# Gate sums of the first attention: from selector products on TensorE to a broadcast through main memory

## Chip, cores and metric

The kernel is one program on one core of a Trainium2 chip. The metric is the device time of that core in microseconds, from one launch to its end; the median of three runs stands for a kernel. One more execution is taken by the hardware profiler, and the rows below come from that one. Lines such as L1019 are lines of the kernel's source.

## The reference, cut to what matters

The reference runs two small transformer blocks of two layers each over 256 tokens of width 1024: an attention with forget gates ("fox"), a latent attention, a gated linear attention, a short convolution, and a feed-forward part after each of them. Only the first attention is touched. It has 16 heads of 64 columns, and its logits carry a sum over a gate:

```python
f_logit = proj[..., 3 * FOX_WIDTH:] + b_f            # one column per head
cum = jnp.cumsum(jax.nn.log_sigmoid(f_logit), axis=1)
s = jnp.einsum('bqhd,bkhd->bhqk', q_blk, k) * scale
logits = s + c_blk[..., None] - c_keys[:, :, None, :]
logits = jnp.where(kpos[None, :] <= qpos[:, None], logits, -jnp.inf)
p = jax.nn.softmax(logits, axis=-1)
```

The term of the query is the same for a whole row and drops out of the softmax, so a kernel needs only to subtract, for each head, one value per key: 16 heads x 256 keys, the same for all query rows.

## The kernel before

Every weight matrix is used in a split form: ScalarE rounds a half chunk of 128 columns to a short float (`w_hi`, L1344), VectorE subtracts that from the raw weights (`w_lo`, L1753), and TensorE makes three products per 128 rows (L782 to L784). SP loads raw chunks of 1 MB into four slots, two half chunks each; a slot is loaded again when VectorE has split the first half of the next chunk. The splits run three halves ahead of TensorE, in four halves of `w_hi` and `w_lo`. All order is written out by hand: each engine has its own instruction list, and semaphores hold it where it needs another's result.

The first attention is a loop over steps `s` that TensorE, ScalarE and VectorE each go through in their own list. Steps 0 to 15 make the projections of queries and keys, one half chunk of 128 columns per step (24 products, about 2.7 us); steps 16 to 23 make the values. The attention follows with a lag of 8 steps (`FOX_LAG`): at the even steps from 8 to 22 TensorE makes the scores of two heads (`fox_scores`), at each step from 8 to 23 VectorE takes one head's maxima (`maxima`), and ScalarE makes its exponentials (`exps`, L1488). VectorE then scales the probabilities by their sums (`norm_probs`), TensorE transposes them, ScalarE copies them out, and from step 18 TensorE multiplies them with the values.

The scores of head e of a pair (e = 0, 1) lie in the PSUM bank `score[e]`: 128 columns for the first query tile, which sees the first 128 keys only, and 256 for the second. Queries and keys of the two heads lie in the two halves of the partitions, so the two heads' products of 64 rows stand on two halves of the array. There are two banks only, and the next pair's scores overwrite them. So `fox_scores(h)` waits until both heads before have gone through their maxima (`logits_ready`), and for the first pair until the gate's sums are there (`cum_ready`, `sel_ready`).

The gate's sums are made on 16 partitions, one per head, in steps 4 to 6: VectorE and ScalarE take turns for the log-sigmoid, and a scan on VectorE (L2017) sums it over the tokens into `f_exp` [16 x 256]. Four more VectorE instructions (L2023, L2026) write it, divided by the scale and split in two short floats, into four groups of rows of `f_cum`; one more (L2002) spreads the constant `pick` to a selector `f_sel` of 128 columns per head. In the scores, a product of `f_sel` with `f_cum` (L1019) adds the head's sums to every row of the bank, on top of queries times keys (L1015).

In the maxima, one VectorE instruction per query tile (L1942, L1944) adds the causal mask, writes the logits and gives each row's maximum; a third (L1950) makes the negative, scaled maximum for the exponentials. `f_cum` also serves TensorE as something to multiply while the first weights arrive (L1052).

POOL has nothing to do in this attention. Its list begins with the sums of squares for the next norm (`straight("ffn0")`), which wait for the attention's output projection.

Of the kernel before, what the change touches and what calls it, by code (L numbers as in the profile page):

```python
# [25 lines left out]
F32 = mybir.dt.float32  # L26
F32R = mybir.dt.float32r
U32 = mybir.dt.uint32
ALU = mybir.AluOpType
# [3 lines left out]
P = 128  # L33
T = 256
# [4 lines left out]
FOX_H, FOX_DH = 16, 64  # L39
# [7 lines left out]
FOX_SCALE = FOX_DH ** -0.5  # L47
# [78 lines left out]
def build(nc, io):  # L126
    ctx = ExitStack()
    with ctx:
# [18 lines left out]
        def sem(name):  # L147
            return ctx.enter_context(nc.semaphore(name))
# [38 lines left out]
        f_probT = sb("f_probT", [P, FOX_T, 384])  # L187
        f_sel = sb("f_sel", [P, FOX_H, P], F32R)
        f_cum = sb("f_cum", [P, T], F32R)
# [144 lines left out]
        key_done = sem("key_done")  # L334
        cum_ready = sem("cum_ready")
        half_turned = [sem(f"half_turned{n}") for n in range(5)]
        rope_step = sem("rope_step")
        rope_cos = sem("rope_cos")
        rope_sin = sem("rope_sin")
        sel_ready = sem("sel_ready")  # L340
        gla_pe = sem("gla_pe")
# [306 lines left out]
        def _(pool):  # L648
# [28 lines left out]
            def gate(stage):  # L677
# [20 lines left out]
                with pool.Fori(0, 5) as i:  # L698
                    for t in (2, 4):
                        pair(t, i)  # L700

            straight("ffn0", dve_evac, DE["FO"])
            zero("mix1")
# [54 lines left out]
        def _(pe):  # L758
# [244 lines left out]
            def fox_scores(h):  # L1003

                stage, n = fox_qk(4 * (h // 4) + 2 + h // 2 % 2)
                pe.wait_ge(dve_evac, DE[stage] + n + 1)
                if h == 0:
                    pe.wait_ge(cum_ready, 4)
                    pe.wait_ge(sel_ready, 1)
                else:  # L1010
                    pe.wait_ge(logits_ready, 2 * (h - 1) + 2)
                for q, cols, keys in ((0, slice(0, 128), 128), (1, slice(128, 384), 256)):
                    for e in range(2):
                        r = slice(64 * e, 64 * e + 64)
                        nc.tensor.matmul(score[e][:, cols], f_q[r, h // 2, q * P:(q + 1) * P], f_k[r, h // 2, 0:keys],  # L1015
                                         start=True, stop=False)
                    for e in range(2):
                        r = slice(64 * e, 64 * e + 64)
                        last = nc.tensor.matmul(score[e][:, cols], f_sel[r, h + e, :], f_cum[r, 0:keys], start=False, stop=True)  # L1019
                        if q:  # L1020
                            last.then_inc(scores_done, 1)
# [723 lines left out]
        def _(dve):  # L1745
# [191 lines left out]

            def maxima(n, base, logit, rmax, nmax, scale):
                g = base + n
                dve.wait_ge(scores_done, g + 1)  # L1940
                s = score[n % 2]
                nc.vector.tensor_tensor_reduce(logit[:, n % 2, 0:128], s[:, 0:128], mask[:, 128:256], 1.0, -3.0e38, ALU.add,  # L1942
                                               ALU.max, rmax[:, n % 2, 0:1]).then_inc(logits_ready, 1)
                nc.vector.tensor_tensor_reduce(logit[:, n % 2, 128:384], s[:, 128:384], mask, 1.0, -3.0e38, ALU.add,  # L1944
                                               ALU.max, rmax[:, n % 2, 1:2]).then_inc(logits_ready, 1)
                dve.wait_ge(logits_ready, 2 * g + 2)
                if scale is None:
                    nc.vector.tensor_tensor(nmax[:, n % 2, :], rmax[:, n % 2, :], q_scale[:, 1, :], ALU.mult).then_inc(negmax_ready, 1)
                else:
                    nc.vector.tensor_scalar(nmax[:, n % 2, :], rmax[:, n % 2, :], -scale, None, ALU.mult).then_inc(negmax_ready, 1)  # L1950
# [29 lines left out]
            for s in range(27):  # L1980
# [13 lines left out]
                if s == 3:  # L1994
# [4 lines left out]
                    nc.vector.tensor_tensor(vec[:, VEC["final1_sq"]:VEC["final1_sq"] + KD], first, first, ALU.mult).then_inc(gains_ready, 1)  # L1999
                if s == 5:  # L2000
                    dve.wait_ge(con_landed, 16)
                    nc.vector.tensor_copy(f_sel[:], pick.unsqueeze(2).broadcast_to([P, FOX_H, P])).then_inc(sel_ready, 1)  # L2002
                if s == 4:
# [15 lines left out]
                if s == 6:  # L2019
                    dve.wait_ge(idle_zero, 1)  # L2020
                    dve.wait_ge(gate_step, 7)
                    for row in (0, 64):
                        nc.vector.tensor_scalar(f_cum[row:row + 16, :], f_exp[:], 1.0 / FOX_SCALE, None, ALU.mult).then_inc(cum_ready, 1)  # L2023
                    dve.wait_ge(cum_ready, 1)
                    for row in (32, 96):
                        nc.vector.scalar_tensor_tensor(out=f_cum[row:row + 16, :], in0=f_exp[:], scalar=1.0 / FOX_SCALE,  # L2026
                                                       in1=f_cum[0:16, :].bitcast(F32), op0=ALU.mult,
                                                       op1=ALU.subtract).then_inc(cum_ready, 1)
                if s < 16:
# [8 lines left out]
                if FOX_LAG <= s < 24:  # L2038
                    maxima(s - FOX_LAG, 0, f_logit, row_max, neg_max, FOX_SCALE)
                if FOX_LAG + 1 <= s < 24:  # L2040
# [305 lines left out]
```

## Time and profile before

| | |
|---|---|
| median of 3 runs | 1117.34 us (1117.2 to 1117.8) |
| the profiled execution: its own time | 1117.06 us |
| its span, first to last instruction | 1115.3 us |
| TensorE busy | 1109.2 us, 99% |
| VectorE busy | 851.9 us, 76% |
| ScalarE busy | 664.5 us, 60% |
| POOL busy | 252.9 us, 23% |
| moved by DMA | 203.02 MB, 182 GB/s |

Busy times are unions of an engine's instructions, and TensorE's instructions overlap: a product of 256 columns shows as 276 ns, while the next one starts about 0.11 us later. For what a group of products costs, their starts and the chain of waits are the better measure. Times of rows are microseconds from the start of the span; the second number of a row in order of time is the instruction's own length, over all of them where several were merged. A transfer's time is from its issue to its landing. An engine's idle time stands in brackets, with the engine and the instruction that ended it.

### The profile page before, as it was taken

The page shows a single profiled execution, that of the slowest core. Times are in us where ns is not written, and L with a number is a line of the kernel's source. Part 1 is how long each engine was busy: PE and PEld are TensorE (multiplying, and loading weights), DVE is VectorE, ACT ScalarE, POOL GpSimd, SP SyncE. Part 2 cuts the span into 40 slices and gives each one's busy share as a digit, 9 for nine tenths or more (in the row PEclk, how much of TensorE's full clock was granted, in tenths as well). Part 3 has the DMA queues.
Part 4 walks back from the last instruction along what each step waited for, and adds up shares of the span by engine and source line. Part 5 has one row for each costly group of instructions (what it writes and reads, how often), then busy time and mean ns, then how long its engine had stood idle before and what let it go on. Part 6 is the DMA issues. An engine that isn't in the chain of part 4 may idle for free.

```text
span 1115.3 us, 26109 instructions
## 1 busy us (share of the span) xinstructions
PE 1109.2 (99%) x9634; PEld 1093.9 (98%) x9634; DVE 851.9 (76%) x1373; ACT 664.5 (60%) x1113; POOL 252.9 (23%) x248
## 2 busy tenths in 40 slices
PE   9999999999999999999999999999999999999998
PEld 9999999999998999999999999999999999999998
DVE  7866877666686977756577699999658888999854
ACT  7666666545577656644466566666455456666544
POOL 0002300001140500011200364544211034444421
PEclk9999999999999999999999999999999999999999
DMA  9533755555652765565464455654666565655461
GB/s 336 191 130 114 227 188 188 190 196 179 170 180 77 223 193 188 178 202 193 150 195 146 152 188 166 205 196 141 207 205 226 173 216 169 201 200 179 150 213 62
DMA packets 206799, 203.02 MB, mean 182 GB/s; under 512 B 9824, under 2 KB 204896, under 8 KB 206736
## 3 DMA queue, kind: packets, MB, share of 16 engines
q1 hardware_dynamic: 206592, 201.90, 56.0%
q8 instruction: 42, 0.69, 0.3%
q10 hardware_dynamic: 144, 0.26, 0.1%
q14 instruction: 21, 0.17, 0.0%
HBM read 201.10 MB, written 1.05 MB: 181 GB/s over the span
## 4 chain that ended last, share of the span: by engine, by line
PE 99%; DVE 0%; issue 0%; ACT 0%; DVEq 0%
PE gemm L782 29%; PE gemm L784 29%; PE gemm L783 29%; PE gemm L814 2%; PE gemm L815 1%; PE gemm L816 1%; PE gemm L791 1%; PE gemm L793 1%; PE gemm L792 1%; PE score L1015 1%; PE gemm L1027 1%; PE score L1147 0%; PE misc L1052 0%; PE misc L844 0%; PE gemm L1163 0%; PE score L1235 0%
## 5 line engine op out<-in xcount | busy, mean ns | idle before, releaser
L1753 DVE TENSOR_TENSOR w_lo<-w_raw,w_hi 128x1024 fp32r<-128x1024 f32 (+2 forms) x401 | 478.9, 1200 | 140.7 <-ACT w_hi L1344 138.8
L1344 ACT CAST w_hi<-w_raw 128x1024 fp32r<-128x1024 f32 (+2 forms) x401 | 400.4, 1004 | 141.8 <-PE gemm L784 136.4
L782 PE MATMUL gemm<-act_a,w_hi 128*128 128x256 f32 (+1 forms) x1688 | 466.6, 276 | 0.0
L784 PE MATMUL gemm<-act_a,w_lo 128*128 128x256 f32 (+1 forms) x1688 | 464.6, 275 | 0.0
L783 PE MATMUL gemm<-act_a,w_hi 128*128 128x256 f32 (+1 forms) x1688 | 464.5, 275 | 0.0
L782 PEld LDWEIGHTS gemm<-act_a,w_hi 128*128 128x128 f32 (+1 forms) x1688 | 316.2, 187 | 2.1 <-issue 1.8
L783 PEld LDWEIGHTS gemm<-act_a,w_hi 128*128 128x128 f32 (+1 forms) x1688 | 316.2, 187 | 0.3
L784 PEld LDWEIGHTS gemm<-act_a,w_lo 128*128 128x128 f32 (+1 forms) x1688 | 316.1, 187 | 0.2
L782 PE MATMUL gemm<-hid,w_hi 128*128 128x256 f32 x864 | 238.2, 276 | 0.0
L784 PE MATMUL gemm<-hid,w_lo 128*128 128x256 f32 x864 | 237.7, 275 | 0.0
L783 PE MATMUL gemm<-hid,w_hi 128*128 128x256 f32 x864 | 237.7, 275 | 0.0
L783 PEld LDWEIGHTS gemm<-hid,w_hi 128*128 128x128 f32 x864 | 162.2, 188 | 0.1
L782 PEld LDWEIGHTS gemm<-hid,w_hi 128*128 128x128 f32 x864 | 162.2, 188 | 0.1
L784 PEld LDWEIGHTS gemm<-hid,w_lo 128*128 128x128 f32 x864 | 162.2, 188 | 0.0
L661 POOL TENSOR_TENSOR sqt<-x 128x256 f32<-128x256 f32 x47 | 54.0, 1149 | 274.7 <-DVE x L1810 190.1
L684 POOL TENSOR_TENSOR tmp<-tmp,tmp 128x256 f32<-128x256 f32 x44 | 67.9, 1543 | 119.5 <-DVE tmp L1885 119.5
L1433 ACT ACTIVATE tmp<-tmp,vec 128x256 f32<-128x256 f32 x88 | 44.9, 511 | 77.7 <-DVE tmp L1870 72.6
L1394 ACT ACTIVATE tmp<-gemm 128x256 f32<-128x256 f32 x64 | 24.6, 384 | 59.3 <-PE gemm L784 59.3
L782 PE MATMUL gemm<-act_b,w_hi 128*128 128x256 f32 x216 | 59.6, 276 | 0.0
L784 PE MATMUL gemm<-act_b,w_lo 128*128 128x256 f32 x216 | 59.4, 275 | 0.0
L783 PE MATMUL gemm<-act_b,w_hi 128*128 128x256 f32 x216 | 59.4, 275 | 0.0
L1885 DVE SCALAR_TENSOR_TENSOR tmp<-tmp,vec,tmp 128x254 f32<-128x254 f32 x88 | 47.7, 542 | 12.7 <-DVE tmp L1882 1.8
(302 smaller groups left out, 1427.7 us busy)
## 6 DMA issues: line engine op xcount, KB each, us to landing
w_raw<-in_ffn_w_up SPq DMA_DIRECT2D x76, 1024.0 KB, 5.2
w_raw<-in_ffn_w_down SPq DMA_DIRECT2D x32, 1024.0 KB, 5.2
w_raw<-in_gla_w_in SPq DMA_DIRECT2D x12, 1024.0 KB, 5.1
w_raw<-in_ffn_w_down SPq DMA_DIRECT2D x16, 768.0 KB, 4.5
w_raw<-in_sc_w_in SPq DMA_DIRECT2D x12, 1024.0 KB, 5.2
w_raw<-in_fox_w_in SPq DMA_DIRECT2D x10, 1024.0 KB, 7.3
w_raw<-in_ffn_w_down SPq DMA_DIRECT2D x16, 640.0 KB, 4.2
w_raw<-in_fox_w_out SPq DMA_DIRECT2D x4, 1024.0 KB, 5.1
```

Of the source, the lines that this page charges most:

```text
L661: nc.gpsimd.tensor_tensor(sqt[:], tile, tile, ALU.mult).then_inc(pool_sq, 1)
L684: nc.gpsimd.tensor_tensor(y, y, tmp2[:, n % 2, :], ALU.mult).then_inc(gated_ready, 1)
L782: nc.tensor.matmul(ps, wh[:, k, cols], act[:, k0 + k, 0, :], start=start and k == 0, stop=False)
L783: nc.tensor.matmul(ps, wh[:, k, cols], act[:, k0 + k, 1, :], start=False, stop=False)
L784: last = nc.tensor.matmul(ps, wl[:, k, cols], act[:, k0 + k, 0, :], start=False, stop=stop and k == nk - 1)
L791: nc.tensor.matmul(ps, wh, act[:, k, 0, :], start=k == 0, stop=False)
L814: nc.tensor.matmul(ps, act[:, k, 0, tok], wh(k), start=k == 0, stop=False)
L1344: nc.scalar.copy(split_half(w_hi, nc_, nj), raw_half(nc_, nj)).then_inc(w_hi_ready, 1)
L1394: nc.scalar.activation(tmp[:, n % 4, :], bank_of(stage, n)[:, 0:T], ACT.Relu).then_inc(act_evac, 1)
L1433: nc.scalar.activation(tmp[:, n % 4, :], tmp2[:, 2 + n % 2, :], ACT.Copy, scale=w).then_inc(tap_ready, 1)
L1753: nc.vector.tensor_tensor(split_half(w_lo, nc_, nj), raw_half(nc_, nj), split_half(w_hi, nc_, nj).bitcast(F32), ALU.subtract).then_inc(w_l ...
L1885: nc.vector.scalar_tensor_tensor(out=y[:, 2:T], in0=u[:, 0:T - 2], scalar=w0, in1=y[:, 2:T], op0=ALU.mult, op1=ALU.add).then_inc(conv_done, 1)
```

## The change

The sums don't go through TensorE any more. VectorE scales `f_exp` in place (one instruction in step 6 in place of the four casts). POOL stores these 16 x 256 numbers to a tensor in main memory, waits until they are there, and reads them back for four heads at a time, each partition all four rows: 128 x 4 x 256 numbers, 512 KB. They land in `f_add`, which has room for two such groups, and 384 columns per head: 128 for the first query tile, 256 for the second. POOL then adds the triangular mask in two instructions of 128 x 512 numbers (one makes the first query tile's columns out of the keys' first half, one masks the second half in place). Groups 0 and 1 are read back at once, before the additions of either; groups 2 and 3 when the maxima of heads 0 to 3, and 4 to 7, are done. The maxima add a head's columns of `f_add` where they added the mask, and wait for its group (`add_ready`). The selector, its copy and its products go, and so do the waits of the first scores for them. `f_sel` had 8 KB per partition, `f_add` has 12.

```diff
@@ POOL's list, ahead of straight("ffn0")
+            pool.wait_ge(gate_step, 8)
+            pool.dma_start(io["cum"][:, :], f_exp[:]).then_inc(cum_stored, 16)
+            pool.wait_ge(cum_stored, 16)
+            pool.wait_ge(con_landed, 16)
+
+            def spread(g):
+                if g >= 2:
+                    pool.wait_ge(logits_ready, 8 * (g - 2) + 8)
+                rows = io["cum"][4 * g:4 * g + 4, :].unsqueeze(0).broadcast_to([P, 4, T])
+                pool.dma_start(f_add[:, g % 2, :, P:P + T], rows).then_inc(cum_spread[g], 16)
+
+            def masked(g):
+                tiles = f_add[:, g % 2].rearrange("p h (n t) -> p h n t", n=3)
+                below = mask[:, P:2 * P].unsqueeze(1).broadcast_to([P, 4, P])
+                pool.wait_ge(cum_spread[g], 16)
+                nc.gpsimd.tensor_tensor(tiles[:, :, 0, :], tiles[:, :, 1, :], below, ALU.add)
+                nc.gpsimd.tensor_tensor(tiles[:, :, 2, :], tiles[:, :, 2, :], below, ALU.add).then_inc(add_ready, 1)
+
+            spread(0)
+            spread(1)
+            masked(0)
+            masked(1)
+            for g in (2, 3):
+                spread(g)
+                masked(g)
             straight("ffn0", dve_evac, DE["FO"])
@@ TensorE, fox_scores
-                if h == 0:
-                    pe.wait_ge(cum_ready, 4)
-                    pe.wait_ge(sel_ready, 1)
-                else:
+                if h:
                     pe.wait_ge(logits_ready, 2 * (h - 1) + 2)
                 for q, cols, keys in ((0, slice(0, 128), 128), (1, slice(128, 384), 256)):
                     for e in range(2):
                         r = slice(64 * e, 64 * e + 64)
-                        nc.tensor.matmul(score[e][:, cols], f_q[r, h // 2, q * P:(q + 1) * P], f_k[r, h // 2, 0:keys],
-                                         start=True, stop=False)
-                    for e in range(2):
-                        r = slice(64 * e, 64 * e + 64)
-                        last = nc.tensor.matmul(score[e][:, cols], f_sel[r, h + e, :], f_cum[r, 0:keys], start=False, stop=True)
+                        last = nc.tensor.matmul(score[e][:, cols], f_q[r, h // 2, q * P:(q + 1) * P], f_k[r, h // 2, 0:keys],
+                                                start=True, stop=True)
@@ VectorE, maxima
-            def maxima(n, base, logit, rmax, nmax, scale):
+            def maxima(n, base, logit, rmax, nmax, scale, added=None):
...
+                own, both = (mask[:, 128:256], mask) if added is None else (added[:, 0:128], added[:, 128:384])
@@ VectorE, steps 5, 6 and 8 to 23
-                if s == 5:
-                    dve.wait_ge(con_landed, 16)
-                    nc.vector.tensor_copy(f_sel[:], pick.unsqueeze(2).broadcast_to([P, FOX_H, P])).then_inc(sel_ready, 1)
                 if s == 6:
-                    dve.wait_ge(idle_zero, 1)
                     dve.wait_ge(gate_step, 7)
-                    for row in (0, 64):
-                        nc.vector.tensor_scalar(f_cum[row:row + 16, :], f_exp[:], 1.0 / FOX_SCALE, None, ALU.mult).then_inc(cum_ready, 1)
-                    dve.wait_ge(cum_ready, 1)
-                    for row in (32, 96):
-                        nc.vector.scalar_tensor_tensor(out=f_cum[row:row + 16, :], in0=f_exp[:], scalar=1.0 / FOX_SCALE,
...
+                    nc.vector.tensor_scalar(f_exp[:], f_exp[:], 1.0 / FOX_SCALE, None, ALU.mult).then_inc(gate_step, 1)
+                    dve.wait_ge(con_landed, 16)
...
                 if FOX_LAG <= s < 24:
-                    maxima(s - FOX_LAG, 0, f_logit, row_max, neg_max, FOX_SCALE)
+                    h = s - FOX_LAG
+                    dve.wait_ge(add_ready, h // 4 + 1)
+                    maxima(h, 0, f_logit, row_max, neg_max, FOX_SCALE, f_add[:, h // 4 % 2, h % 4, :])
```

## Rows read from the trace of the kernel before

**Rows 1.** The page, the chain that ended last: share of the span by engine

```profile
PE 99%; DVE 0%; issue 0%; ACT 0%; DVEq 0%
```

**Rows 2.** TensorE in order of time, first pair: start, us, line, operation, count

```profile
34.65 0.31 PE L1019 MATMUL score<-f_cum,f_sel 64*128 64x128 f32 x2
34.79 0.65 PE L1015 MATMUL score<-f_k,f_q 64*128 64x256 f32 x4
35.09 0.47 PE L1019 MATMUL score<-f_cum,f_sel 64*128 64x256 f32 x2
35.49 0.39 PE L782 MATMUL gemm<-act_a,w_hi 128*128 128x256 f32 x1
```

**Rows 3.** Chain of waits, 34 to 42 us: start, us, what stands in it

```profile
34.90 0.06 PE score L1019 x2
...
35.44 0.12 PE score L1019 x2
...
41.25 0.42 PE score L1015 x4
```

**Rows 4.** VectorE in order of time; in brackets idle time before and its releaser

```profile
27.54 0.41 DVE L2013 SCALAR_TENSOR_TENSOR f_z<-f_z,f_exp 16x256 f32<-16x256 f32 x1
...
30.04 0.59 DVE L2023 TENSOR_SCALAR f_cum<-f_exp 16x256 fp32r<-16x256 f32 x2
...
35.59 0.29 DVE L1942 CUSTOM_DVE_ANT_0 f_logit<-score,con 128x128 f32<-128x128 f32 x1 [0.65 <-PE score L1019]
...
36.34 1.22 DVE L1753 TENSOR_TENSOR w_lo<-w_raw,w_hi 128x1024 fp32r<-128x1024 f32 x1
38.56 0.42 DVE L1931 TENSOR_TENSOR f_q<-gemm,rstd 128x256 f32<-128x256 f32 x1 [1.00 <-PE gemm L784]
...
39.11 0.42 DVE L1944 CUSTOM_DVE_ANT_0 f_logit<-score,con 128x256 f32<-128x256 f32 x1
...
46.16 0.42 DVE L1944 CUSTOM_DVE_ANT_0 f_logit<-score,con 128x256 f32<-128x256 f32 x1
...
64.77 0.29 DVE L1942 CUSTOM_DVE_ANT_0 f_logit<-score,con 128x128 f32<-128x128 f32 x1 [1.53 <-PE score L1019]
```

**Rows 5.** ScalarE in order of time: the gate's last step

```profile
26.77 0.42 ACT L1533 ACTIVATE f_exp<-f_exp 16x256 f32<-16x256 f32 x1
```

**Rows 6.** DMA issues by transfer: KB each, median us from issue to landing

```profile
w_raw<-in_mla_w_kv_b SPq DMA_DIRECT2D x4, 512.0 KB, 5.1
w_raw<-in_w_first SPq DMA_DIRECT2D x3, 512.0 KB, 6.0
...
x<-in_xP ACTq DMA_DIRECT2D x1, 256.0 KB, 3.1
g_bias<-in_gla_b_gate SPq DMA_DIRECT2D x1, 256.0 KB, 5.6
...
outP<-x SPq DMA_DIRECT2D x1, 128.0 KB, 1.9
```

**Rows 7.** SP's queue in order of time, 33 to 35 us

```profile
33.14 0.37 SPq L519 DMA_DIRECT2D w_raw<-in_fox_w_in  x1
```

**Rows 8.** Busy us of PE, PEld, DVE, ACT, POOL; granted clock, DMA share, GB/s

```profile
30.00:32.00 2.00, 2.00 (x20) 2.00 (x19) 1.88 (x7) 0.39 (x2) 0.00 (x0) 1.00 1.02 353
```

**Rows 9.** VectorE and POOL in order of time, 106 to 123 us

```profile
106.68 1.43 DVE L1753 TENSOR_TENSOR w_lo<-w_raw,w_hi 128x1024 fp32r<-128x1024 f32 x1
...
119.38 1.41 POOL L661 TENSOR_TENSOR sqt<-x 128x256 f32<-128x256 f32 x1
...
121.82 0.61 POOL L661 TENSOR_TENSOR sqt<-x 128x256 f32<-128x256 f32 x1
122.51 0.81 POOL L663 TENSOR_TENSOR ssq<-ssq,sqt 128x256 f32<-128x256 f32 x1
```

**Rows 10.** The same columns as rows 8, at the end of the span

```profile
1111.00:1112.00 1.00, 0.00 (x0) 0.00 (x0) 0.71 (x2) 0.64 (x1) 0.00 (x0) 1.00 0.39 130
...
1114.50:1115.30 0.80, 0.00 (x0) 0.00 (x0) 0.00 (x0) 0.00 (x0) 0.00 (x0) 0.80 0.00 0
```

More of the change, by code:

```diff
@@ L187, in build @@
         f_probT = sb("f_probT", [P, FOX_T, 384])
-        f_sel = sb("f_sel", [P, FOX_H, P], F32R)
+        f_add = sb("f_add", [P, 2, 4, 384])
         f_cum = sb("f_cum", [P, T], F32R)
@@ L334, in build @@
         key_done = sem("key_done")
-        cum_ready = sem("cum_ready")
+        cum_stored = sem("cum_stored")
+        cum_spread = [sem(f"cum_spread{n}") for n in range(FOX_H // 4)]
+        add_ready = sem("add_ready")
         half_turned = [sem(f"half_turned{n}") for n in range(5)]
@@ L339, in build @@
         rope_sin = sem("rope_sin")
-        sel_ready = sem("sel_ready")
         gla_pe = sem("gla_pe")
@@ L1941, in maxima @@
                 s = score[n % 2]
-                nc.vector.tensor_tensor_reduce(logit[:, n % 2, 0:128], s[:, 0:128], mask[:, 128:256], 1.0, -3.0e38, ALU.add,
+                own, both = (mask[:, 128:256], mask) if added is None else (added[:, 0:128], added[:, 128:384])
+                nc.vector.tensor_tensor_reduce(logit[:, n % 2, 0:128], s[:, 0:128], own, 1.0, -3.0e38, ALU.add,
                                                ALU.max, rmax[:, n % 2, 0:1]).then_inc(logits_ready, 1)
-                nc.vector.tensor_tensor_reduce(logit[:, n % 2, 128:384], s[:, 128:384], mask, 1.0, -3.0e38, ALU.add,
+                nc.vector.tensor_tensor_reduce(logit[:, n % 2, 128:384], s[:, 128:384], both, 1.0, -3.0e38, ALU.add,
                                                ALU.max, rmax[:, n % 2, 1:2]).then_inc(logits_ready, 1)
@@ L2019, in _ @@
                 if s == 6:
-                    dve.wait_ge(idle_zero, 1)
                     dve.wait_ge(gate_step, 7)
-                    for row in (0, 64):
-                        nc.vector.tensor_scalar(f_cum[row:row + 16, :], f_exp[:], 1.0 / FOX_SCALE, None, ALU.mult).then_inc(cum_ready, 1)
-                    dve.wait_ge(cum_ready, 1)
-                    for row in (32, 96):
-                        nc.vector.scalar_tensor_tensor(out=f_cum[row:row + 16, :], in0=f_exp[:], scalar=1.0 / FOX_SCALE,
-                                                       in1=f_cum[0:16, :].bitcast(F32), op0=ALU.mult,
-                                                       op1=ALU.subtract).then_inc(cum_ready, 1)
+                    nc.vector.tensor_scalar(f_exp[:], f_exp[:], 1.0 / FOX_SCALE, None, ALU.mult).then_inc(gate_step, 1)
+                    dve.wait_ge(con_landed, 16)
                 if s < 16:
@@ L2341 @@
           for name, v in arrays.items()}
+    io["cum"] = nc.dram_tensor("fox_cum", (FOX_H, T), F32, kind="Internal").ap()
     io["out"] = nc.dram_tensor("outP", (T, D), F32, kind="ExternalOutput").ap()
```

## The prediction

> **What bounds the kernel now.** I read the page's chain of waits first: of what ended last, TensorE has 99% of the span [rows 1], and what VectorE, ScalarE or a transfer holds up is next to nothing. So two rules hold: a microsecond taken out of TensorE's own instructions is a microsecond gained, and a microsecond for which TensorE stands still is lost for good, as it has nowhere else a gap to make it up. VectorE, ScalarE and POOL count only where they make TensorE wait. Next I read TensorE in order of time around the first pair of heads (34 to 36 us) and the chain there, for what the selector products cost; then VectorE in order of time from the gate's scan to the second pair's scores (27 to 42 us), for how late the mask sums may come; then the transfers, since two of them now stand on that path.
>
> **What goes.** Each of the 8 pairs loses four products: two of 128 and two of 256 columns. In the chain of the first pair they have 0.06 and 0.12 us [rows 3], 0.18 together, since the two halves of the array work side by side. By the starts, the first two push the following products from 34.65 to 34.79, 0.14 us [rows 2], and the other two stand 0.12 in the chain, 0.26 together. 8 x 0.18 = 1.44 and 8 x 0.26 = 2.08; I take 8 x 0.20 = 1.6 us. Far bound: the last start to the next ordinary product is 0.40 us (35.09 to 35.49), so 8 x 0.54 = 4.3 us; but whatever stands last in the block needs that time to drain, so I leave nearly all of it out. The lower bound is nothing, if weight loads that hide behind the selectors come into the open.
>
> On VectorE the selector copy and three of the four casts of the sums go. That gains nothing by itself: at step 8 VectorE waits 0.65 us for TensorE, and at step 9 1.00 us [rows 4]. The maxima read the tile of sums where they read the mask, same shape, 0.29 and 0.42 us; I cost that at nothing. The waits of the first scores on the casts and on the selector go; the casts began at 30.04 [rows 4], more than four microseconds before the first selector product at 34.65 [rows 2], so TensorE did not wait for them and nothing is gained.
>
> **What comes, as a chain of its own.** Before the maxima of head 0 there are now, one behind the other: scale the sums on VectorE, store 16 KB to main memory from POOL's queue, wait for it, read back 512 KB for heads 0 to 3, issue another 512 KB for heads 4 to 7, and two additions of 128x512 on POOL. POOL's queue is otherwise empty here (0.00 busy in [rows 8]; its old work waits for the attention's output), so what stands behind each wait is only this chain. Its steps:
>
> Start. ScalarE's last step of the gate ends at 26.77 + 0.42 = 27.19 [rows 5], and f_z started at 27.54 [rows 4]; with the selector copy gone it can start some 0.3 us earlier. The scaling takes the place of the first cast at 30.04, half of 0.59 us long. So it ends at 30.05 (30.33 if nothing moves).
>
> Store. No row shows a transfer issued by POOL. Nearest: 128 KB to main memory in 1.9 us when nothing else runs, and 256 KB in 5.6 us when issued into the stream of weights [rows 6]. The DMA engines are full from 30 to 32 us, share 1.02 [rows 8], so I take the nearer row in size and direction, 1.9, plus 0.8 for sharing: 2.7. It lands at 32.75.
>
> Spread. Bounds: 256 KB from an otherwise unused queue in 3.1 us, 512 KB in 6.0 us inside the first rush of loads; the same size later, 5.1 us [rows 6]. Here the second 512 KB is issued right behind, and a weight load runs at the same time: the one that SP issued at 33.14 [rows 7], which waits for a split on VectorE and comes somewhat earlier now, as that engine has three casts less to do before it. POOL can't add before it has issued the second transfer either. I take 5.1 + 0.5 = 5.6, and 0.2 us for two semaphores: 38.55.
>
> Additions. POOL's 128x256 operations take 0.61, 0.81 and 1.41 us [rows 9]; the long ones lie beside VectorE's weight splits. VectorE stands still here, waiting for this very result, so 0.81 per 256 columns: 4 x 0.81 = 3.2 (bounds 4 x 0.61 = 2.4 and 4 x 1.41 = 5.6). The sums with the mask are ready at A = 41.8.
>
> **How late may they come?** The maxima of head 0 started at 35.59 [rows 4]. VectorE's queue behind them holds: the end of head 0 (0.75 us), the split of step 11's weights (1.22), the scaling of step 9 and the maxima of head 1 (38.56 to 39.53, 0.97). TensorE's scores of heads 2 and 3 wait for all four, as they overwrite the same banks; with 0.1 for semaphores they can start at A + 3.05. POOL's second pair of additions runs meanwhile, and a split beside POOL takes 1.43 instead of 1.22 [rows 4, 9], so A + 3.25. They started at 41.25 in the chain [rows 3], now 0.2 earlier: 41.05. So TensorE waits A - 37.8: with A = 41.8, 4.0 us. ScalarE's exponentials of head 0 and its next weight cast, and SP's next weight load (which waits for the split) move by the same, but the weights of step 11 are split 1.3 us before the scores can start, and four raw slots hold those after it. After that every step has its old distances again, so the stall is paid once.
>
> The later groups: heads 8 to 11 may be read back when the maxima of head 3 are done, 46.6 [rows 4], some 50 with the stall. The same 5.6 + 0.2 + 3.2 gives 59; the maxima of head 8 stood at 64.77, then past 67, so 8 us are left, and with both upper bounds (6.0 + 5.6) still 5. Heads 12 to 15 have the same distance of four heads. Costed at nothing; if they were late, what is lost is just that lateness, once each. The additions for heads 4 to 7 end near 45, before head 4's turn.
>
> Sum: -1.6 + 4.0 = +2.4 us. The profiled execution took 1117.06 us, span 1115.3 and 1.8 around it, so 1119.5 for its like; the median of the runs stands 0.28 above it, so 1119.7.
>
> The Trainium skill ("DMA: Bandwidth & Descriptors", section "Anatomy of one DMA — SWDGE (gpsimd) path") gives a transfer issued by GpSimd about 2.0 us plus its bytes over 436 GB/s. By that, an estimate is 2.04 for the store and 3.2 for the first read-back, A = 38.7, a wait of 0.9 and -0.7 us in all. No run here shows such a transfer yet; the trace's other transfers of 512 KB took 5.1 and 6.0 [rows 6].
>
> **Rivals.** (a) The chain is hidden. For it: all its parts at their lower bounds, 30.05 + 1.9 + 3.1 + 0.2 + 2.4, give A = 37.65, no wait, and -1.6 remain: 1115.7, not slower. Against it: the DMA engines are full when it starts [rows 8], and two transfers and a weight load overlap. It is whole from A = 37.8 downward; I count to it every A below 40.5, a wait under 2.7 us, 1115.7 to 1118.4. The result by the rule of the skill falls here. (b) The chain is much later: the store waits behind the stream of weights (5.6) or the read-backs of 128 copies of a few rows are issued slowly, so that the additions, queued behind the second one on POOL, start late. A past 43; with all upper bounds 30.33 + 5.6 + 6.0 + 0.2 + 5.6 = 47.7, a wait of 9.9, +8.3: 1125.6; in the middle, A = 45, +5.6: 1122.9. For it: 5.6 us for 256 KB spread over all partitions from main memory, the one transfer of this kind [rows 6]. And a wait so long may bring the clock down: past 1111 TensorE did nothing, and in the last 0.8 us the granted clock is 0.80 on average [rows 10], that is, part of it at 1.2 of 2.4 GHz. Each microsecond of work at the low level costs half of one; I allow 2 us. A wait of 4.0 us may touch this as well. (c) The block of scores gains far more than the chain of waits says, towards 4.3 us, with a short wait: 1114 to 1115. (d) The products went, but weight loads take their place and nothing is gained: +4.0, 1121.3, inside the range of the forecast.
>
> **Chances.** The forecast with (d), A from 40.5 to 43: 0.46. (a): 0.26. (b): 0.24. (c): 0.04. The forecast's own range is 1118.4 to 1121.5. A measurement of this kernel can tell about 0.2%, 2.2 us, from no change. The forecast lies just past that line: of its 0.46 I put 0.28 over and 0.18 under it. With (b), slower 0.52; (a) but for 0.02, and 0.18, same 0.42; (c) and the rest of (a), faster 0.06. The range reaches from (a), 1115.6, into (b), 1124.5.
>
> **What will show it.** TensorE's gap: before the scores of heads 2 and 3 it should stand still for about 4 us, with VectorE's maxima of head 0 released by POOL near 41.8 instead of by TensorE at 35.6, and no second such gap at heads 8 and 12. The pairs should take 0.2 us less each. The store's issue to landing should be near 2.7, the first read-back near 5.6, an addition near 1.6. If TensorE never waits there, the chain's price is wrong and (a) holds; if POOL's additions start past 40, (b). The prediction fails as a whole if TensorE waits somewhere else for this data, or if the rest of the span changes by more than a microsecond.

## The result and the profile after

The changed kernel takes 1122.69 us (median of 6 runs, 1121.21 to 1123.61), the kernel before 1117.38 (6 runs, 1117.06 to 1117.80): a ratio of 1.0044, 95% interval 1.0035 to 1.0054, so 5.3 us slower. The forecast was 1119.7; the result lies inside the range given with it, 1115.6 to 1124.5, and outside the forecast's own, 1118.4 to 1121.5. The profiled execution of after has a span of 1121.0 us, 5.7 more than that of before, and 1.8 us around it, as before.

First the page's chain of what ended last, by engine. TensorE had 99% [rows 1]:

```profile
PE 95%; issue 3%; DMA 1%; DVE 0%; POOL 0%; ACT 0%; POOLq 0%; DVEq 0%
```

For the first time a transfer is on it. What TensorE waited for between 30 and 100 us (us in total, times, longest) is one row:

```profile
PE score L1038 <- DVE row_max L1965: 4.1, 1, 4.1
```

That row names VectorE, which only stood in between. The chain of waits of after goes further back (start, us, what stands in it):

```profile
31.09 4.05 DMA fox_cum<-f_exp
...
35.44 4.44 DMA f_add<-fox_cum
39.95 1.31 POOL f_add L718
41.26 1.25 POOL f_add L719
42.53 0.29 DVE f_logit L1963
...
43.66 1.21 DVE w_lo L1773
44.87 0.34 DVE f_q L1951
...
45.41 0.34 DVE f_logit L1965
...
45.91 1.65 PE score L1038 x8
```

The reader sees the chain that the prediction wrote down: store, read-back, two additions, the maxima of head 0, and behind them in VectorE's queue a weight split, the queries and the maxima of head 1, until TensorE may write the banks of heads 2 and 3 at 45.91, 4.09 us after it had nothing else to do. At heads 8 and 12 there is no second gap. The last row holds something more: eight products that overlap to 0.86 us elsewhere stand for 1.65. TensorE came back at half its clock. After's windows (length; busy us of PE, of PEld, which is TensorE's loading of weights, of DVE, ACT and POOL; then the granted clock, DMA share, GB/s):

```profile
42.00:44.00 2.00, 0.00 (x0) 0.00 (x0) 1.44 (x6) 0.22 (x1) 2.00 (x3) 1.00 0.00 0
44.00:45.00 1.00, 0.00 (x0) 0.00 (x0) 1.00 (x2) 1.00 (x5) 1.00 (x1) 0.98 0.00 0
45.00:46.00 1.00, 0.09 (x2) 0.12 (x2) 0.96 (x7) 0.70 (x1) 1.00 (x1) 0.50 0.11 13
...
48.00:50.00 2.00, 2.00 (x11) 2.00 (x10) 1.93 (x10) 1.54 (x6) 0.00 (x0) 0.50 0.76 261
50.00:52.00 2.00, 2.00 (x12) 2.00 (x12) 0.69 (x1) 0.86 (x1) 0.00 (x0) 0.55 0.09 10
52.00:54.00 2.00, 2.00 (x19) 2.00 (x18) 1.13 (x7) 0.48 (x1) 0.00 (x0) 1.00 0.94 305
```

From about 45 to 51.8 the granted clock is 0.50, which is 1.2 of 2.4 GHz. TensorE works through 5.8 us of that, and a window of 2 us shows 11 or 12 products where it shows 19 afterwards. What this costs can be read from the starts of the scores of heads 2 and 3 and of heads 4 and 5, first in after, then in before:

```profile
45.91 1.65 PE L1038 MATMUL score<-f_k,f_q 64*128 64x128 f32 x8 [4.09 <-DVE row_max L1965]
...
55.85 0.93 PE L1038 MATMUL score<-f_k,f_q 64*128 64x128 f32 x8
```

```profile
41.18 0.49 PE L1015 MATMUL score<-f_k,f_q 64*128 64x128 f32 x4
...
48.63 0.49 PE L1015 MATMUL score<-f_k,f_q 64*128 64x128 f32 x4
```

The same work takes 9.94 us in after and 7.45 in before. Without the selector products it should take 0.24 us less than in before (next rows), so the lower clock cost 9.94 - 7.21 = 2.7 us beyond the gap.

The products did go. TensorE in order of time, first pair in after:

```profile
35.20 0.93 PE L1038 MATMUL score<-f_k,f_q 64*128 64x128 f32 x8
36.05 0.39 PE L808 MATMUL gemm<-act_a,w_hi 128*128 128x256 f32 x1
```

From its first product to the next ordinary one the pair takes 0.85 us, against 34.40 to 35.49, 1.09 us, in before (the last of these is in [rows 2]). 8 x 0.24 = 1.9 us gained.

The sum of the two profiled executions: gap +4.1, half clock +2.7, products -1.9, and +0.8 because the first scores come at 35.20 in this execution of after instead of 34.40. Together +5.7, which is what was seen. The 0.8 arises in the first 8 us, before anything that was changed has run: TensorE's first weight product starts at 6.06 instead of 5.88, and the first six follow each other every 0.21 us instead of every 0.12, which is the spacing that they have later on at a clock of 0.50 (the clock column reads 1.00 there). Nothing shows it to be the change's: the first scores lie between -0.1 and +0.7 us of before's in the traces of the twelve experiments.

### The profile page after: what moved, and what is told of

It reads as the page before. It is cut to its first block, busy times and chain, and to the rows that moved or that the text cites. A ratio compares the mean times of both kernels' runs of the same rounds, so it can differ in the third digit from the quotient of the medians.

```text
span 1121.0 us, 26070 instructions
## 1 busy us (share of the span) xinstructions
PE 1110.9 (99%) x9602; PEld 1094.2 (98%) x9602; DVE 852.1 (76%) x1369; ACT 664.6 (59%) x1113; POOL 268.7 (24%) x261
## 4 chain that ended last, share of the span: by engine, by line
PE 95%; issue 3%; DMA 1%; DVE 0%; POOL 0%; ACT 0%; POOLq 0%; DVEq 0%
PE gemm L808 28%; PE gemm L810 28%; PE gemm L809 28%; PE gemm L840 2%; PE gemm L841 1%; PE gemm L842 1%; PE gemm L817 1%; PE gemm L819 1%; PE gemm L818 1%; PE score L1038 1%; PE gemm L1047 1%; PE score L1167 0%; DMA f_add<-fox_cum 0%; DMA fox_cum<-f_exp 0%; PE misc L870 0%
```

## The experiments

The questions: is the gap what costs the time, and do the products' 1.9 us come in full without it? Does the clock fall because TensorE pauses? Is the store slow by itself, by its queue, or behind other transfers? Each kernel ran beside the kernel before on the same chip, which took 1117.31 to 1117.40 us (medians). Diffs are against the changed kernel, but for the last, and cut to the lines that the question turns on.

**No wait at the first group.** Heads 0 to 3 add the plain mask (left out: their gate sums), so nothing waits for the chain; all transfers and additions still run.

```diff
-                    dve.wait_ge(add_ready, h // 4 + 1)
+                    if h >= 4:
+                        dve.wait_ge(add_ready, h // 4 + 1)
```

> The maxima of heads 0 to 3 add the plain mask and wait for no sums; the gate's sums of these four heads are left out. Store, read-backs, additions and the waits of heads 4 to 15 stay. Theory 1 (the loss is the one wait before the maxima of head 0 and the low clock behind it): no gap on TensorE, clock 1.00 throughout, only the gain of the lost products is left, 8 x 0.23 = 1.8 us: 1115.6, or 1116.4 if the 0.8 us by which the start of the changed kernel ran late in its trace belong to the change. Rival (the transfers and POOL's additions hold up VectorE and the weights wherever they run): the time stays over 1119, with small gaps at several places.

Measured: 1117.2 us (10 runs, 1116.53 to 1118.48), ratio 0.9998 [0.9989, 1.0008]. The 5.5 us of loss is gone with the wait, but some 1.8 us of gain is missing, so the gap isn't the whole story. The trace (of an execution 1.1 us above the median) says where: TensorE now waits 1.40 and 0.65 us for the probabilities. VectorE in order of time around the first of these:

```profile
39.57 0.42 DVE L1966 CUSTOM_DVE_ANT_0 f_logit<-score,con 128x256 f32<-128x256 f32 x1
...
40.03 1.29 DVE L1972 TENSOR_SCALAR neg_max<-row_max 128x2 f32<-128x2 f32 x1
...
41.42 2.48 DVE L1980 TENSOR_SCALAR f_prob<-f_prob,inv_sum 128x128 f32<-128x128 f32 x2
```

and POOL in the same stretch:

```profile
39.98 1.31 POOL L719 TENSOR_TENSOR f_add<-f_add,con 128x512 f32<-128x512 f32 x1 [3.21 <-DMA f_add<-fox_cum]
41.26 1.27 POOL L720 TENSOR_TENSOR f_add<-f_add,con 128x512 f32<-128x512 f32 x1
42.49 1.25 POOL L719 TENSOR_TENSOR f_add<-f_add,con 128x512 f32<-128x512 f32 x1
```

`neg_max`, on 128 x 2 numbers, takes 0.17 us elsewhere and 1.29 here; it ends at 41.32, when POOL's first addition ends (41.29). The two `f_prob` take 0.55 elsewhere and 2.48 here, ending just behind the third addition (43.90 and 43.74). The maxima, which read PSUM, keep their 0.42. So a new theory, P: a VectorE instruction that reads and writes SBUF alone can stand until POOL's running addition ends. It goes the other way too. In the changed kernel a weight split that began at 43.66 keeps its 1.21 us, and the addition beside it, 1.25 to 1.31 us otherwise, is the one that stands:

```profile
43.69 2.32 POOL L719 TENSOR_TENSOR f_add<-f_add,con 128x512 f32<-128x512 f32 x1
```

The Trainium skill states a rule of this form ("SBUF — State Buffer", section "SBUF: two separate sides"): VectorE and GpSimd share a pair of ports, and of a GpSimd instruction and a VectorE instruction that runs in a two-port mode or has two inputs in SBUF, whichever starts first holds the pair for its whole length while the other blocks. The ends agree with that within 0.2 us here; which mode VectorE ran in is in no row.

**Fill the gap with 36 products of zeros.**

```diff
+                if h == 2:
+                    for n in range(36):
+                        nc.tensor.matmul(misc[:, 0:T], f_cum[:, 0:P], f_cum[:], start=True, stop=True)
```

> The changed kernel with 36 products of zeros of 128x256 (about 4.1 us) into an idle bank on TensorE, just before it waits for the maxima of heads 0 and 1; results as in the changed kernel. Theory 1: the time until the scores of heads 2 and 3 stays, but the clock stays at 1.00, and the 2.8 us that the low clock cost come back: 1119.7 to 1120.0, with runs close together. Rival (the clock fell for another reason, or what it cost is made up later): within 0.5 us of the changed kernel, 1122.2 to 1123.2. If filling costs more than it saves, the scores start later than 4.7 us after those of the kernel before.

Measured: 1122.37 us (4 runs), ratio 1.0040 [1.0024, 1.0056]: no gain, where the rival had put it. But the trace shows that the fill was too short to decide. In it (1.2 us above the median) the chain was later, with the read-back at 5.33 us, and a VectorE split met an addition (2.39 us in place of 1.21; the two began 0.02 us apart, and here it was the split that stood), so TensorE still stood for 2.33 us, and behind that the clock fell. TensorE first:

```profile
47.82 0.93 PE L1041 MATMUL score<-f_k,f_q 64*128 64x128 f32 x8 [2.33 <-DVE row_max L1968]
```

and a window behind it, with the clock at 0.50:

```profile
50.00:52.00 2.00, 2.00 (x11) 2.00 (x11) 1.93 (x10) 1.42 (x6) 0.00 (x0) 0.50 0.76 266
```

**Store and first read-backs from ScalarE's queue.**

```diff
-            pool.dma_start(io["cum"][:, :], f_exp[:]).then_inc(cum_stored, 16)
+                if s == 8:
+                    act.wait_ge(gate_step, 8)
+                    act.dma_start(io["cum"][:, :], f_exp[:]).then_inc(cum_stored, 16)
```

> The store and the first two read-backs are issued by ScalarE (ahead of and behind its weight cast of step 8) instead of POOL; all else as in the changed kernel. Theory 1a (the chain is long because the transfers are issued by POOL): the store lands in about 2.5 us instead of 4.05 and the read-back in about 3.5 instead of 4.4, the gap shrinks from 4.2 to under 2 us, the clock stays up: 1117 to 1118. Theory 1b (it is long because the DMA engines are full and main memory is slow to answer): store and read-back take what they took, 4 and 4.4, the gap shrinks by less than 1 us, with the clock still falling in some runs: 1120 to 1122.

Measured: 1121.29 us (5 runs, 1120.93 to 1122.33), ratio 1.0036 [1.0022, 1.0049]; 1.4 us less than with POOL's queue, within what those runs scatter. Its chain of waits:

```profile
30.20 4.63 DMA fox_cum<-f_exp
34.85 4.50 DMA f_add<-fox_cum
39.50 1.31 POOL f_add L715
```

The store takes 4.63 us from ScalarE's queue, 4.05 from POOL's in after. So POOL's queue is not what makes it long. TensorE's pause is no shorter in this trace, 4.24 us, but the clock was at 0.50 for only 3.4 us. One rule of the Trainium skill speaks to this (same page and section): VectorE in a two-port mode keeps GpSimd from writing the descriptors of a transfer that it issues. Here it needn't be the cause, as ScalarE's store, which GpSimd doesn't issue, took 4.63 us.

**Selectors for heads 0 to 3, spread sums for heads 4 to 15.** 6 of 8 pairs have no selector products, and the sums come in time.

```diff
+                if h >= 4:
+                    dve.wait_ge(add_ready, h // 4)
+                maxima(h, 0, f_logit, row_max, neg_max, FOX_SCALE, f_add[:, h // 4 % 2, h % 4, :] if h >= 4 else None)
```

> Heads 0 to 3 keep selector products and plain mask as in the kernel before; heads 4 to 15 take the sums through main memory as in the changed kernel, groups 1 and 2 read back at once, group 3 after the maxima of head 7. Theory 1: nobody waits for the sums, 6 pairs gain 0.23 us each: 1117.4 - 1.4 = 1116.0, faster than both kernels; with a late start as in the changed kernel's trace 1116.8. Rival (transfers and additions disturb): no faster than before, 1117.4 or more.

Measured: 1117.33 us (11 runs), ratio 0.9999 [0.9990, 1.0008]; 1.3 us above what was expected, and about where the rival had put it. TensorE waits once for the probabilities of this attention, behind VectorE instructions stretched in the same way. TensorE in order of time:

```profile
47.20 0.33 PE L1016 MATMUL trans<-con,f_prob 128*128 128x128 f32 x1 [1.07 <-DVE f_prob L1991]
```

VectorE ahead of that:

```profile
43.60 0.92 DVE L1983 TENSOR_SCALAR neg_max<-row_max 128x2 f32<-128x2 f32 x1
...
44.62 2.52 DVE L1991 TENSOR_SCALAR f_prob<-f_prob,inv_sum 128x128 f32<-128x128 f32 x2
```

**Theory P, the additions taken away.** The kernel without the first wait, and without POOL's additions (left out too: the mask of heads 4 to 15).

```diff
-                nc.gpsimd.tensor_tensor(tiles[:, :, 0, :], tiles[:, :, 1, :], below, ALU.add)
-                nc.gpsimd.tensor_tensor(tiles[:, :, 2, :], tiles[:, :, 2, :], below, ALU.add).then_inc(add_ready, 1)
```

> As the kernel in which heads 0 to 3 add the plain mask and nothing waits, and POOL's additions are left out as well: the maxima of heads 4 to 15 read the spread gate sums as they landed (left out: the gate sums of heads 0 to 3, the mask of heads 4 to 15). Theory P (POOL's 128x512 additions hold up VectorE's additions and multiplications from SBUF, each until the running addition ends, and TensorE waits for the probabilities): neg_max stays at 0.17 us and the pair of f_prob at 0.55, TensorE has no wait for f_prob, and the 8 pairs of heads keep their gain: 1115.5 us. Theory S (the gain is lost elsewhere, at the start or to the transfers themselves): 1117.2, as with the additions.

Measured: 1115.43 us (11 runs, 1114.89 to 1115.74), ratio 0.9983 [0.9974, 0.9992]. With the same transfers and no additions the gain is there in full, 1.9 us, and TensorE waits for no probabilities. VectorE in the step shown above:

```profile
39.65 0.17 DVE L1959 TENSOR_SCALAR neg_max<-row_max 128x2 f32<-128x2 f32 x1
...
39.92 0.55 DVE L1967 TENSOR_SCALAR f_prob<-f_prob,inv_sum 128x128 f32<-128x128 f32 x2
```

The additions cost 1117.2 - 1115.43 = 1.8 us, and in neither trace does TensorE wait for POOL.

**Theory P, the additions cut.** As with selectors for heads 0 to 3, but POOL adds tiles of 128 x 128, eight for a group.

```diff
+                for h in range(4):
+                    tile = f_add[:, g % 2, h].rearrange("p (n t) -> p n t", n=3)
+                    nc.gpsimd.tensor_tensor(tile[:, 0, :], tile[:, 1, :], mask[:, P:2 * P], ALU.add)
+                    nc.gpsimd.tensor_tensor(tile[:, 2, :], tile[:, 2, :], mask[:, P:2 * P], ALU.add).then_inc(add_ready, 1)
```

> Heads 0 to 3 by selector products, heads 4 to 15 by spread gate sums, and POOL's additions cut into tiles of 128x128 (8 of about 0.33 us for a group, in place of 2 of 1.28). Theory P: a VectorE instruction waits at most for one short addition, so neg_max, the two f_prob and w_lo lose up to 0.33 us each, some 1 us in a step in place of 3, and TensorE's wait of 1.07 us shrinks to 0.3 or less: 1116.2 us (1115.9 to 1116.6). Rival: what counts is the total of POOL's work beside VectorE, however it is cut: 1117.3 as with long additions.

Measured: 1116.12 us (11 runs, 1115.88 to 1116.59), ratio 0.9991 [0.9982, 1.0000]; 1.2 us less than with long additions, though POOL spends more time in all (0.45 us for a short addition; 0.33 was expected). VectorE in the step where it lost most:

```profile
43.23 0.53 DVE L1983 TENSOR_SCALAR neg_max<-row_max 128x2 f32<-128x2 f32 x1
...
43.86 0.87 DVE L1991 TENSOR_SCALAR f_prob<-f_prob,inv_sum 128x128 f32<-128x128 f32 x2
```

0.7 us in place of 2.7, and TensorE waits for nothing.

**Fill with 56 products.** The edit as with 36 (`range(56)`).

> The changed kernel with 56 products of zeros (7 us, in place of 36 with 4.5 us) ahead of TensorE's wait for the first group. Theory C (the clock falls because TensorE pauses): no pause over 0.3 us before the scores of heads 2 and 3, the clock stays at 1.00 behind them, products every 0.113 us; the fill ends at 48.0, so the time is 1120.4 us where the maxima come as late as with 36 products (47.7) and up to 1121.9 where they come at 45.9. Rival: the clock falls whatever TensorE does there (products every 0.21 us up to 52): 1122.4 to 1124.

Measured: 1122.18 us (4 runs, 1121.96 to 1122.48), 0.3 above the expected span of times. The mechanism is as expected: no pause, and the clock holds. The window that was at 0.55 in the changed kernel and at 0.50 with 36 products:

```profile
50.00:52.00 2.00, 2.00 (x19) 2.00 (x19) 1.93 (x7) 1.98 (x6) 0.00 (x0) 1.00 0.01 2
```

So the clock fell because TensorE stood still (theory C). The time is no better, since the fill takes 6.87 us (41.55 to 48.35, where the scores begin), and 4.1 of gap with 2.7 of half clock is 6.8.

**Short additions in the changed kernel, counted for each head.** The additions as cut above, and `dve.wait_ge(add_ready, h + 1)`.

> The changed kernel with POOL's additions cut into 128x128, and the maxima of each head wait for that head's two alone. Theory: the first maxima come 0.7 us behind the landing in place of 2.6, so 1.9 us earlier, at 40.6, and TensorE's pause goes from 4.1 to about 2.2 us; the clock still falls for some 4 us: 1120.8 us; 1118.7 if the shorter pause leaves the clock at 1.00. Rival: VectorE is held up by the pieces all the same (each of its steps by 0.33, five or six in the slot) and the pause is 3.5 or more: 1122.

Measured: 1120.69 us (8 runs, 1119.02 to 1122.11), ratio 1.0029 [1.0018, 1.0039], as the theory gave. The trace is of an execution 1.1 us above the median, with the read-back at 5.27 us, so the pause in it is 3.49, not 2.2, and close to what the rival gave; the additions ahead of the first maxima take 0.9 us in place of 2.6.

```profile
44.85 1.65 PE L1038 MATMUL score<-f_k,f_q 64*128 64x128 f32 x8 [3.49 <-DVE row_max L1965]
```

The time agrees, the pause in the one trace does not, and what a median execution looks like wasn't seen.

**The gate bias of the second attention loaded later.** Theory D: the store stands behind transfers in flight.

```diff
-            sp.dma_start(g_bias[:], io["gla_b_gate_2"][0:1, :].partition_broadcast(P)).then_inc(gla_small_landed, 16)
-            sp.dma_start(g_up[:], io["g_up"]).then_inc(gla_small_landed, 16)
             plain("FV", w, [2 * D + CW * j for j in range(4)])
+            sp.dma_start(g_bias[:], io["gla_b_gate_2"][0:1, :].partition_broadcast(P)).then_inc(gla_small_landed, 16)
+            sp.dma_start(g_up[:], io["g_up"]).then_inc(gla_small_landed, 16)
```

> The changed kernel with SyncE's loads of the second attention's gate bias and gate matrix (256 and 96 KB, issued at 27.7 and 28.3 us) moved behind the four weight loads that follow. Theory D (the store of 16 KB takes 4.0 us because it stands behind the loads in flight): issued at 31.1 it lands in 2.7 us or less, by 33.8 in place of 35.1; the read-backs and additions follow 1.3 us earlier, TensorE's pause is 2.8 us in place of 4.1, and the time 1121.4 us. Rival: a store and its semaphore take 4 us here whatever else is in flight: 1122.7, the pause 4.1.

Measured: 1122.48 us (5 runs, 1120.25 to 1122.76), ratio 1.0045 [1.0031, 1.0059]: no gain that can be told, and nearer to the rival's 1122.7 than to the 1121.4 expected. The trace, of the lowest of these executions, has the chain

```profile
30.20 3.13 DMA fox_cum<-f_exp
...
33.63 4.92 DMA f_add<-fox_cum
```

The store takes 3.1 us, less than the 4.0 to 4.6 of the kernels with the early bias, but more than the 2.7 expected, and the read-back 0.5 more than in after; the pause is 3.65. In this trace theory D is right on the direction of the store, and the read-back gave half of it back. What the slower executions did isn't in a trace, so the kernel's time doesn't bear theory D out.

**All three together:** late bias, short additions, and the first read-back cut into heads 0 and 1, then 2 and 3.

```diff
+            spread(0, 0, 2, first_pair)
+            spread(0, 2, 2)
+            spread(1)
```

> As the kernel with the late gate bias, with POOL's additions in tiles of 128x128 counted for each head, and the first read-back cut into heads 0 and 1 (256 KB), then 2 and 3. Theory D and P together: the store lands by 33.8, the first 256 KB in 3.3 us (an estimate between half of the 4.4 that 512 KB took and 4.4) by 37.3, two additions of 0.45 us end by 38.3, the second maxima 3.4 us later at 41.7, and TensorE, free at 41.5, waits 0.2 us or not at all; the clock stays at 1.00: 1115.8 us (1115.4 to 1116.6). Rival: half the bytes land no sooner, first maxima at 39.4, the pause 1.3 to 2 us and the clock falls behind it: 1118.5 to 1120.

Measured: 1117.63 us (11 runs, 1116.81 to 1118.45), ratio 1.0001 [0.9992, 1.0010]: between its two expectations. The chain of waits:

```profile
31.01 2.88 DMA fox_cum<-f_exp
...
34.19 4.58 DMA f_add<-fox_cum
38.84 0.46 POOL f_add L717
```

TensorE at the end of that chain:

```profile
42.77 0.93 PE L1042 MATMUL score<-f_k,f_q 64*128 64x128 f32 x8 [1.04 <-DVE row_max L1969]
```

Half the bytes took as long as all of them (4.58 against 4.44): as its rival said, the read-back isn't made shorter by asking for less ahead of the rest. The pause is 1.04 us, and behind it the granted clock stays at 1.00. TensorE also waits twice, 0.5 us in all, for probabilities.

**One pair by selectors.** Heads 0 and 1 by selectors, 2 to 15 by spread sums, short additions, late bias: `h >= 2` where the kernel for two pairs has `h >= 4`.

> Only heads 0 and 1 by selector products; heads 2 to 15 by spread gate sums, the additions in tiles of 128x128 counted for each head, the gate bias loaded later, the first read-back only heads 2 and 3. Seven pairs drop their products in place of six: 0.23 us less than with two pairs. Theory P: the sums of heads 2 and 3 with the mask are ready by 40.2, before the maxima of head 2 (42.4 in the kernel before), so nothing waits for them, and VectorE loses at most 0.33 us to a short addition: 1115.9 us (1115.6 to 1116.4). Rival: the additions, now 2 us earlier against VectorE's steps, meet f_prob or neg_max where TensorE waits for them: 1116.6 to 1117.6.

Measured: 1115.66 us (11 runs, 1115.31 to 1115.91), ratio 0.9984 [0.9975, 0.9993]. It beats both kernels, by 1.7 and 7.0 us, though 0.16% is little. TensorE waits nowhere in this attention. The sums of head 2 came at 42.49 in place of 40.2, 0.43 us after VectorE was free, which TensorE didn't feel. What made them late is the read-back: 256 KB took longer here than 512 KB in the changed kernel, though the store had taken only 1.9 us.

```profile
f_add<-fox_cum POOLq DMA_DIRECT2D x1, 256.0 KB, 6.5
fox_cum<-f_exp POOLq DMA_DIRECT2D x1, 16.0 KB, 1.9
```

**The additions alone.** The kernel before, with four POOL additions of 128 x 512 that nobody uses, started when the maxima of head 0 are done.

```diff
+            pool.wait_ge(logits_ready, 2)
+            for n in range(4):
+                nc.gpsimd.tensor_tensor(extra[:, n % 2], some, some, ALU.add).then_inc(extra_done, 1)
```

> The kernel before, all by selector products, and nothing of the change but four additions of 128x512 on POOL, whose results nobody uses, started when the maxima of head 0 are done (36.6 us). Theory P: POOL's additions hold up VectorE's neg_max and the two f_prob of the next step by up to 1.25 us each, TensorE waits 0.7 to 2 us for the probabilities of head 0: 1118.0 to 1119.3 us. Theory S (the loss with the spread sums comes from the transfers or the start): 1117.3, no wait of TensorE.

Measured: 1117.17 us (11 runs, 1117.05 to 1117.69), ratio 0.9998 [0.9989, 1.0007]: a miss for the price (1118.0 to 1119.3 were expected), not for the mechanism. VectorE in the next step:

```profile
39.91 0.91 DVE L1959 TENSOR_SCALAR neg_max<-row_max 128x2 f32<-128x2 f32 x1
...
40.92 1.33 DVE L1967 TENSOR_SCALAR f_prob<-f_prob,inv_sum 128x128 f32<-128x128 f32 x2
```

0.74 and 0.78 us are lost, so additions alone do stretch VectorE with no transfer near. But `f_prob` ends at 42.25, and TensorE's transposes come at 42.60: there was room for 1.9 us and 1.5 were used. So additions cost TensorE nothing unless they use up this room. In the kernel without the first wait they lay across two of VectorE's steps and the transposes came earlier; that this is what made them cost 1.8 us there is a reading of the two traces, not a run of its own.

## Why the prediction came out as it did

- **Inside the range, but not by the forecast's sum.** 1122.7 is in the part of the range that rival (b) added. By the prediction's own sign, a rest of the span that changes by more than a microsecond, the sum failed: the lower clock behind the gap is 2.7 us of such a change. The forecast's own upper bound is also not what its A of 43 gives: 5.2 us of wait less 1.6 is 1120.9, not 1121.5.
- **The frame held.** What TensorE loses is lost for good, and the gap was the main term: one pause, before the scores of heads 2 and 3, 4.09 us against 4.0 forecast, released by POOL; none at heads 8 and 12.
- **The clock was left out of the sum.** This is the step that failed: the prediction wrote "A wait of 4.0 us may touch this as well" and put 2 us on it only in rival (b), for a later chain. It touched it, for 2.7 us in the profiled execution; that alone is 2.7 of the 3.0 us between forecast and result. The fill with 56 products shows the cause: no pause, no fall. How long the low clock lasts varies from trace to trace, and not with the pause: TensorE worked at 0.50 for 5.8 us in after (pause 4.09) and 5.9 with short additions (3.49), but about 3.4 with ScalarE's queue (4.24), with the late bias (3.65) and with 36 products of zeros (2.33). From the scores of heads 2 and 3 to those of heads 4 and 5 that is 2.7 us more in the first two and 1.6 in the other three. It may be part of why the changed kernel's runs scatter by 2.4 us and before's, with no pause, by 0.7; no run separates it from the scatter of the transfers.
- **Within the gap two sizes were wrong against each other.** The store took 4.05 us where 2.7 was forecast, the read-back 4.44 where 5.6 was, two additions 2.6 where 3.2 was. The sums were ready at 42.5 in an execution that began 0.8 us late, 41.7 by before's clock, against 41.8: right by luck rather than by its parts. The store: wherever the bias loads stood ahead of it, it landed between 34.5 and 35.2, whether issued at 30.20 (4.63 us) or, with two pairs by selectors, at 32.38 (2.4). With one pair by selectors, the bias out of the way and a DMA share of 0.10 from 32 to 34, it took 1.9. The 1.9 of [rows 6] was the price without company, and 0.8 for sharing was too little. That the loads ahead of it are what held the store is read from these landings; the one run made for it, with the late bias, moved the store and not the kernel's time.
- **Selector products: -1.9 us, forecast -1.6,** from the 0.20 per pair taken and 0.24 found. The full gain shows in a time of its own without POOL's additions (1115.43). Rival (d), no gain, is excluded; so is (c), a gain towards 4.3.
- **POOL's additions were costed as POOL's time only.** [Rows 9] had the hint, a split of 1.43 us beside POOL, and the prediction charged 0.2 us for that, but didn't ask what happens to VectorE's other instructions. In after most of it hides in the gap that was there anyway (`neg_max` at 43.21 takes 0.54 us, 0.37 too much on the way to TensorE); with the gap removed it took 1.8 us, the whole gain.
- **Rival (a)** fell with the chain's length. Rival (b)'s number, 1122.9 at A = 45, is the time that came, for a reason that only half fits: the clock, not a later chain. By the rule of the Trainium skill on transfers from GpSimd ("DMA: Bandwidth & Descriptors", section "Anatomy of one DMA — SWDGE (gpsimd) path"), 2.0 us plus the bytes over 436 GB/s, an estimate was 2.04 and 3.2 us; the traces show 4.05 and 4.44 beside the weight stream, and 1.9 for the store with the DMA engines nearly idle, where it agrees.

## What to carry to other kernels

Price a stall of TensorE twice, for the pause and for the time at the lower clock behind it, and look in the trace for what pause leaves the clock alone (here 1.40 us did, 2.33 did not). Before moving an operation to POOL, list the VectorE instructions that run beside it with both ends in SBUF, the small ones too: each may stand for a whole POOL instruction, so cut POOL's work into short instructions where VectorE is on the path. A path through main memory with two transfers in a row costs 8.5 us in the changed kernel and 7.5 to 9.7 in the traces; give it to the work that is needed that much later (heads 2 to 15), and keep the old way for the first (heads 0 and 1).

## What was not expected of the hardware

- Pauses of 1.04 us (all three together), 1.07 (two pairs by selectors) and 1.40 (no wait at the first group) left TensorE's granted clock at 1.00; pauses of 2.33 us and more were followed by 0.50, for 3.4 or 6.8 us. Between 1.40 and 2.33 nothing was measured.
- A VectorE instruction on 128 x 2 numbers took 1.29 us beside POOL's additions, 0.17 without; those with an operand in PSUM kept their length. Beside a weight split that had begun first, it was POOL's addition that took 2.32 us in place of 1.25.
- A read-back of 256 KB spread over all partitions took 4.58 us (all three together) and 6.5 (one pair by selectors), one of 512 KB 4.44 to 5.33 where heads 0 to 3 were read first, each with more of the same queued behind it: the number of bytes alone didn't set it, and what did is open.
